# Odd mixer, set-up and cached rows of an eight-core trunk kernel: weights, passes, statistics and stores in another order

**Profile.** How to read it: one execution, slowest core, us unless ns; L and a number is a source line. 1 busy time by engine, 2 the same in 40 slices (tenths; PEclk the granted TensorE clock), 3 DMA queues, 4 the chain that set the end, 5 groups by cost and what they waited for, 6 DMA issues and landing times.

```text
span 1737.9 us, 30497 instructions; the slowest of 8 cores (1707.9 to 1737.9 us)
## 1 busy us (share of the span) xinstructions
PE 1522.8 (88%) x9240; PEld 808.0 (46%) x9341; DVE 982.8 (57%) x1760; ACT 829.3 (48%) x2050; POOL 276.3 (16%) x597
## 2 busy tenths in 40 slices
PE   4779777899999985799999889999889758999996
PEld 2445454444444431344444356664345324566542
DVE  7836775666634334856544667773233458677533
ACT  3465246755523334755531466662332357666411
POOL 3300011400012000400012420001210006000022
PEclk9879868999999997999999999999999879999998
DMA  9430125476710582186732465569028541767431
GB/s 160 72 60 1 38 50 156 85 122 116 128 25 1 141 179 53 28 152 119 129 110 98 116 124 110 110 110 30 5 70 183 116 104 17 145 110 134 2 58 50
DMA packets 57703, 157.09 MB, mean 90 GB/s; under 512 B 23355, under 2 KB 23611, under 8 KB 47977
## 3 DMA queue, kind: packets, MB, share of 16 engines
q0 software_dynamic: 17888, 93.89, 32.9%
q1 hardware_dynamic: 39657, 61.26, 15.4%
HBM read 231.43 MB, written 18.07 MB: 144 GB/s over the span
## 4 chain that ended last, share of the span: by engine, by line
PE 67%; DVE 10%; DMA 9%; issue 5%; ACT 3%; SPq 3%; POOL 2%; DVEq 0%; ACTq 0%; POOLq 0%
PE bank L980 18%; PE bank L985 17%; PE bank L1006 16%; DMA arena<-gsd 4%; PE bank L919 3%; PE bank L1216 2%; PE bank L1190 2%; SPq L1113 2%; PE bank L1195 2%; DMA gsd<-arena 2%; PE bank L1710 1%; DVE arena L829 1%; PE bank L759 1%; DMA arena<-c 1%; DMA cfs<-arena 1%
## 5 line engine op out<-in xcount | busy, mean ns | idle before, releaser
L980 PE MATMUL bank<-arena 128*128 128x512 bf16 (+2 forms) x1747 | 345.9, 340 | 7.5 <-DVE arena L1077 3.5
L985 PE MATMUL bank<-arena 128*128 128x512 bf16 (+2 forms) x1743 | 344.1, 339 | 0.9
L1006 PE MATMUL bank<-arena 128*128 128x512 bf16 (+1 forms) x1465 | 324.4, 380 | 1.8 <-issue 0.2
L1085 DVE SCALAR_TENSOR_TENSOR arena<-arena 128x512 f32<-128x512 f32 (+2 forms) x220 | 141.7, 644 | 187.6 <-ACT arena L1048 187.2
L980 PEld LDWEIGHTS bank<-arena 128*128 128x128 bf16 x1760 | 172.4, 99 | 143.4 <-issue 11.8
L985 PEld LDWEIGHTS bank<-arena 128*128 128x128 bf16 x1760 | 173.1, 98 | 136.5 <-issue 2.7
L1006 PEld LDWEIGHTS bank<-arena 128*128 128x128 bf16 (+1 forms) x1496 | 145.7, 98 | 174.8 <-issue 2.9
L797 DVE SCALAR_TENSOR_TENSOR arena<-arena,bank 128x512 f32<-128x512 f32 (+1 forms) x136 | 91.5, 685 | 226.2 <-PE bank L1006 208.9
L1043 ACT COPY arena<-bank 128x512 f32<-128x512 f32 (+2 forms) x220 | 110.5, 502 | 227.9 <-PE bank L980 227.9
L782 ACT ACTIVATE bank<-arena 128x512 f32<-128x512 f32 (+1 forms) x136 | 81.2, 597 | 231.9 <-DVE arena L797 229.4
L1048 ACT ACTIVATE arena<-bank,arena 128x512 f32<-128x512 f32 (+2 forms) x220 | 154.8, 704 | 0.0
(11 more groups left out here) (254 smaller groups left out, 1755.7 us busy)
## 6 DMA issues: line engine op xcount, KB each, us to landing
arena<-w_gu POOLq DMA_DIRECT2D x44, 1024.0 KB, 10.1
arena<-w_dn POOLq DMA_DIRECT2D x44, 512.0 KB, 12.5
arena<-gsd SPq DMA_DIRECT2D x48, 263.0 KB, 7.2
arena<-lngb SPq DMA_DIRECT2D x8, 1024.0 KB, 9.6
arena<-xp SPq DMA_DIRECT2D x16, 512.0 KB, 5.8
arena<-w_inc POOLq DMA_DIRECT2D x8, 1024.0 KB, 10.7
yp<-arena SPq DMA_DIRECT2D x16, 512.0 KB, 2.7
gsd<-arena SPq DMA_DIRECT2D x16, 263.5 KB, 6.8
```

What stands on the lines that cost most here:

```text
L980: ins = pe.matmul(gb[:, :n], sv[:, k, j * 128:(j + 1) * 128], XB[:, k, c0:c0 + n], start=k == 0, stop=k == 7)
L985: ins = pe.matmul(ub[:, :n], sv[:, k, 256 + j * 128:256 + (j + 1) * 128], XB[:, k, c0:c0 + n], start=k == 0, stop=k == 7)
L1006: ins = pe.matmul(bk, HID[:, k, c:c + n], WDN[:, k, h * 512:(h + 1) * 512], start=k == 0, stop=k == NH - 1)
L1085: dve.scalar_tensor_tensor(aa[:, :p], g[:, 1:1 + p], colP(fcw + NH + hj), aa[:, :p], ALU.mult, ALU.add).then_inc(*S.tap1(st, l, r))
```

**Starting point.**

| | before |
|---|---|
| median of 3 executions | 1734.22 us (1733.01 to 1738.26) |
| profiled execution | 1739.39 us |
| its span, slowest core (core 0) | 1737.9 us |
| spans of the 8 cores | 1707.9 to 1737.9 us |
| TensorE busy | 1522.8 us (88%) |
| VectorE busy | 982.8 us (57%) |
| ScalarE busy | 829.3 us (48%) |
| GpSimd busy | 276.3 us (16%) |
| mean granted TensorE clock, core 0 | 0.941 |
| chain that ended last: PE / DVE / DMA / issue / SyncE's queue | 67% / 10% / 9% / 5% / 3% |
| convolution matmuls (L1216), idle before them for copies (arena<-gsd) | 39.6 us, 5 times |

**Computes.**

```
def _odd_mixer(x, cache, w_in, conv_w, conv_b, ln_g, ln_b, w_out):
    z = x @ w_in                                       # 1024 -> 2048
    g = z[..., :D_C] * sigmoid(z[..., D_C:])
    h, new_cache = _causal_dwconv(g, cache, conv_w, conv_b)    # 31 taps, depthwise
    h = silu(_layer_norm(h, ln_g, ln_b))
    return h @ w_out, new_cache

def _conv_ffn(x, cache, w_gate, w_up, conv_w, conv_b, w_down):
    gate, new_cache = _causal_dwconv(x @ w_gate, cache, conv_w, conv_b)   # 3 taps
    return (silu(gate) * (x @ w_up)) @ w_down, new_cache

# even mixer, of which set-up builds B, C and Toeplitz matrices:
    u_a, u_b, v_b = split(x @ w_in)
    y_a, s_last = _s5(u_a, s0, ...)
    y_b = u_b * _spatial_gate(_layer_norm(v_b, ...), sgu_w, sgu_b)
```

**Modification.** Odd mixer: w_oc is issued when the four copies of channel block 7 have landed, not when the last pass of block 4 is done; the order of passes and of statistics is another; the square of the mean is taken by ScalarE; a Silu of one column is run twice ahead of its use. Set-up: two groups of copies stand ahead of the v norms. Cached FFN rows: their stores come one projection row earlier and ahead of the column stores and of the row copy, and the first two `ccc` loads follow them directly.

```diff
     PASSES = ([], [(0, 0), (0, 512), (1, 0), (1, 512), (2, 0), (2, 512)],
-              [(3, 0), (3, 512), (4, 0), (4, 512), (5, 0), (6, 0), (7, 0), (5, 512), (6, 512), (7, 512)])
+              [(3, 0), (3, 512), (4, 0), (4, 512), (5, 0), (6, 0), (5, 512), (6, 512), (7, 0), (7, 512)])
...
-        return ([[(k, t) for t in tl] for k in range(5)] + [[(k, tl[0])] for k in (5, 6, 7)]
-                + [[(k, t) for t in tl[1:]] for k in (5, 6, 7)])
+        first, later = [[(k, tl[0])] for k in range(8)], [[(k, t) for t in tl[1:]] for k in range(8)]
+        return ([[(k, t) for t in tl] for k in range(5)]
+                + [first[5], first[6], later[5], first[7], later[6], later[7]])
...
     def dve_var(dve, tag, n):
-        bm, be = bank((tag, "m"))[:, :n], bank((tag, "e"))[:, :n]
+        be = bank((tag, "e"))[:, :n]
         m2 = ln_bufs(tag, n)[0]
-        dve.wait_ge(*S.st_m[tag, 7])
-        dve.tensor_copy(m2, bm).then_inc(*S.ln_m2(tag, 0))
-        dve.wait_ge(*S.ln_m2[tag, 0])
-        dve.tensor_tensor(m2, m2, bm, ALU.mult).then_inc(*S.ln_m2(tag, 1))
-        dve.wait_ge(*S.ln_m2[tag, 1])
+        dve.wait_ge(*S.ln_m2[tag])
...
+    def act_m2(act, tag, n):
+        act.wait_ge(*S.st_m[tag, 7])
+        act.activation(ln_bufs(tag, n)[0], bank((tag, "m"))[:, :n], AF.Square).then_inc(*S.ln_m2(tag))
+
+    def act_warm_silu(act):
+        act.wait_ge(*S.half[0])
+        act.activation(SGN[:, 5:6], SGN[:, 4:5], AF.Silu).then_inc(*S.warm())
...
         def store_cfs(i):
-            if st == 1 and 1 <= i <= 3:
-                h0, cols = CF_COLS[i - 1]
+            if st == 1 and i <= 2:
+                h0, cols = CF_COLS[i]
...
     def sp_ffn(sp, st, l):
...
         if st == 1:
+            cfs = D["cfs"][l].rearrange("(s k) c -> s k c", k=2)
+            cfc = D["cfc"][l].rearrange("(s k) c -> s k c", k=2)
+            for i, (h0, cols) in enumerate(CF_COLS):
+                sp_store(sp, ("cfs", l), i, NS, cols, cfs[:, 1, h0 * 128:h0 * 128 + cols])
+            if l == 0:
+                sp_load_ccc(sp, (0, 1))
             sp.wait_ge(*S.cfp_col[l, NH - 1])
             for kk in range(2):
                 sp.dma_start(out=D["cfp"][l][kk].rearrange("(j p) -> p j", p=128), in_=CFP[:, :, kk],
                              allow_slow_non_contiguous=True).then_inc(*S.cf_out.dma(l, kk))
-            cfs = D["cfs"][l].rearrange("(s k) c -> s k c", k=2)
-            cfc = D["cfc"][l].rearrange("(s k) c -> s k c", k=2)
             sp.dma_start(out=cfs[:, 0, :], in_=cfc[:, 1, :]).then_inc(*S.cf_out.dma(l, 2))
-            for i, (h0, cols) in enumerate(CF_COLS):
-                sp_store(sp, ("cfs", l), i, NS, cols, cfs[:, 1, h0 * 128:h0 * 128 + cols])
             sp.wait_ge(*S.cf_out[l, 2])
...
     def pool_outc(pool, st):
-        pool.wait_ge(*S.conv_mm[st, 4, 512])
+        for j in range(4):
+            pool.wait_ge(*S["gs%d%d" % (7 % 3, j)][st, 7])
...
     def act_odd(act, st):
...
                 if gi == 2:
+                    if i == VAR_AT:
+                        for ct2 in range(4, 8):
+                            act.wait_ge(*S["gsd%d" % (ct2 % 3)][st, ct2])
+                        act_m2(act, tl[0][0], tl[0][2])
                     act_c_sq(act, st, cs[i])
         act_rs(act, tl[0][0], tl[0][2])
         for step in cs[len(PASSES[2]):]:
             act_c_sq(act, st, step)
+        for tag, c0, n, ti in tl[1:]:
+            act_m2(act, tag, n)
+        act_warm_silu(act)
...
         for tag, c0, n, ti in tl[1:]:
             act_rs(act, tag, n)
+        act_warm_silu(act)
...
     def dve_odd(dve, st):
...
                 for i, (ct, c0) in enumerate(PASSES[gi]):
+                    dve_c_rb(dve, st, cs[i])
                     if i == VAR_AT:
                         for ct2 in range(4, 8):
                             dve.wait_ge(*S["gsd%d" % (ct2 % 3)][st, ct2])
                         dve_var(dve, tl[0][0], tl[0][2])
-                    dve_c_rb(dve, st, cs[i])
...
     def sp_odd(sp, st):
         sp_gain(sp, (st, "mix", 1), (st, "ffn", 0))
         if st == 1:
-            for q in range(4):
-                sp_load(sp, ("ccc",), q, D["ccc"][q * 120:(q + 1) * 120, :], 120, 1024)
+            sp_load_ccc(sp, (2, 3))
...
     def pe_even(pe):
...
         pe_setup_bm(pe)
+        pe_setup_k(pe)
         pe_v(pe, 0, 1)
         pe_rowsum(pe)
-        pe_setup_k(pe)
...
     def act_even(act):
...
         act_ue(act, 0)
+        act_setup_bm(act)
         act_v_norm(act, 0, 0)
-        act_setup_bm(act)
+        act_setup_k(act)
         act_v(act, 0, 1)
-        act_setup_k(act)
         act_tables(act, 0)
```

More of the change, by code:

```diff
@@ L88 @@
     "vec_sample": ("sns0", "tq", "sns", "ya_s"),
-    "ln_vec": ("rb", "ln_m2", "ln_var", "ln_eps", "ln_sub", "hat"),
-    "ln_act": ("sq", "ln_log", "ln_rs"),
+    "ln_vec": ("rb", "ln_var", "ln_eps", "ln_sub", "hat"),
+    "ln_act": ("sq", "ln_m2", "ln_log", "ln_rs", "warm"),
     "ln_pe": ("st_m", "st_e"),
@@ L992, in store_cfs @@
         def store_cfs(i):
-            if st == 1 and 1 <= i <= 3:
-                h0, cols = CF_COLS[i - 1]
+            if st == 1 and i <= 2:
+                h0, cols = CF_COLS[i]
                 pe.wait_ge(*S.newg[l, NH - 1])
-                pe_store(pe, ("cfs", l), i - 1, NS, cols, lambda k: NEWG[:, h0 + k, :])
+                pe_store(pe, ("cfs", l), i, NS, cols, lambda k: NEWG[:, h0 + k, :])
         def half(bk, h, i, c, n):
@@ L1064, in store_cfs @@
         def store_cfs(i):
-            if st == 1 and 1 <= i <= 3:
-                act_store(act, ("cfs", l), i - 1, NS, CF_COLS[i - 1][1])
+            if st == 1 and i <= 2:
+                act_store(act, ("cfs", l), i, NS, CF_COLS[i][1])
         act_project(act, st, "ffn", l, store_cfs)
@@ L1099, in dve_ffn, with sp_load_ccc @@
         dve_project(dve, st, "ffn", l, lambda i: X32R[i], lambda i: dve.wait_ge(*S.aff[(st, "mix", l, i)]))
+    def sp_load_ccc(sp, parts):
+        for q in parts:
+            sp_load(sp, ("ccc",), q, D["ccc"][q * 120:(q + 1) * 120, :], 120, 1024)
     def sp_ffn(sp, st, l):
@@ L1256, in act_odd @@
         cs = c_stats(st)
+        tl = stage_tiles(st, "c", 1)
         r = 0
@@ L1290, in act_odd @@
                 if gi == 2:
+                    if i == VAR_AT:
+                        for ct2 in range(4, 8):
+                            act.wait_ge(*S["gsd%d" % (ct2 % 3)][st, ct2])
+                        act_m2(act, tl[0][0], tl[0][2])
                     act_c_sq(act, st, cs[i])
-        tl = stage_tiles(st, "c", 1)
         act_rs(act, tl[0][0], tl[0][2])
```

**Forecast.** The prediction took TensorE (88% busy) to bound the kernel, so only waits between its matmuls could shrink. Its terms, -34 - 2 + 2 + 6 - 12 - 7 = -47, took 1734 to 1687 us, range 1674 to 1703 us.

**After the run.** New time over old: 0.9733, so faster.

The kernel after takes 1686.31 us (median of 4 executions, 1685.47 to 1689.90) against 1733.62 us for the kernel before (4 executions, 1728.61 to 1738.26): the ratio is 0.9733, with a 95% interval of 0.9708 to 0.9757. The medians lie 47 us apart, and the ratio makes it 46 us (42 to 51). Ratios and intervals use only executions in which neither die ran slower than the other at a lower granted clock, while a median of times is over all of them.

A forecast was written before the change was run, and what follows sets the result against it.

The forecast's parts named there:

- The two convolution waits: Both odd mixers, before pass (7, 0): nearly all of TensorE's 17.65 and 16.66 us waits for block 7's copies go, -34 us.
- the lower clock behind them: Odd mixers: the first matmuls after each of the two waits, which run at the lower clock, give another -2 us.
- late weights: Odd mixers: w_oc blocks start later and may be waited for, above all in the second half, +6 us together.
- the four terms forecast for the odd mixers: Both odd mixers: -34 convolution waits, -2 first matmuls at the lower clock, +2 tail, +6 w_oc blocks starting later.
- The tail: Last pass to output projection: about 9.3 us, about 1 more in each half as first-tile statistics close later, +2 us.
- Cached rows: Second half: TensorE's 6.60 us FFN wait and 6.51 us wait for the first ccc load should both go, -12 us.
- Set-up: Set-up: waits of 4.72 us (BM copies) and 7.36 us (Toeplitz copies) shrink; ScalarE's tables and VectorE's chain keep part, -7 us.

The follow-up runs named there:

- the kernel in which no wait for w_oc is left: The kernel after, with SyncE's copy of the cached convolution rows issued only when both w_oc blocks have landed: 1679.76 us, ratio 0.9719 to the kernel before.

**Why the prediction was right, and where its sizes were off.**

The forecast was 1687 us (1674 to 1703), the time 1686.31 us.

The main cause of the gain is that the weight loads for the odd mixer's projection no longer run beside the shifted copies that its last convolution passes wait for. Before, the last copy of block 7 was issued together with three 1024 KB loads and TensorE stood still for 17.65 and 16.66 us. With that one edit alone (the loads issued once the copies have landed) the last copy landed in 7.0 us instead of the 22.5 us that it took before with the loads beside it, the waits were 1.54 and 1.76 us on the slowest core, and the kernel took 1706.28 us, ratio 0.981 (0.9752 to 0.9868), 23 to 43 us less. The two stages with these waits became 15.7 and 12.5 us shorter.

Point by point:

- The two convolution waits, forecast -34 us and -2 us for the lower clock behind them: right in size. The odd mixers' stages shrank by 17.0 us and 13.7 us in the median of the cores (18.7 and 13.5 us between the slowest cores), part of the price of the late weights already taken off the second. With the projection of half 2, 2.1 us longer, this makes -28.6 us, where the four terms forecast for the odd mixers add up to -34 - 2 + 2 + 6 = -28 us. Of the term for the lower clock, the 32 matmuls right behind each wait show 2.8 us: they took 3.23 and 3.35 us before and 1.91 us after. The forecast gave the credit to the moved loads and the new order of passes together. The runs part them: the new order of passes and statistics alone took 1726.97 us and left waits of 11.17 and 10.48 us; on top of the moved loads it is worth 1.3 us in the first half and no more than the spread of the stage in the second.
- The tail, forecast about +1 us in each half: 0.1 us in the first half and 0.9 us in the second. From the start of the last pass's matmuls to the projection in half 1 it was 672.14 to 683.36 us before and 652.06 to 663.43 us after, 11.2 against 11.4 us, on every core. In half 2 the late weights hide it in the kernel after; with the new order of passes and statistics alone the median of the cores went from 9.9 to 10.8 us. Closing the first tile's statistics one pass later was nearly paid back by the square on ScalarE and the table loaded early; the runs don't part these two.
- The late weights, forecast +6 us: right. None in half 1, and in half 2 TensorE waited 7.92 and 2.65 us on the slowest core (2.6 to 12.0 us together over the cores). Moving the 1856 KB copy of the cached convolution rows behind these loads took 5.7 us off the median of the cores, and the two loads then landed after 10.8 and 18.0 us instead of 17.9 and 23.7 us.
- Cached rows, forecast -12 us: right in mechanism, and the size depends on the core. In the median of the cores it was 8.5 us, in the mean about 11 us, and between the slowest cores 18.5 us (9.8 and 8.7). That part alone took 1721.67 us, ratio 0.9905, about 16 us less. The first of the two stages with these waits, the down projection, ran from 91.0 to 104.9 us over the cores before and from 90.1 to 90.3 us after: the change took away a spread, and a metric of the slowest core is paid for the worst of it.
- Set-up, forecast -7 us: this step was mis-sized. It measured 5.4 us (4.9 us alone, ratio 0.9954), of which 1 us may be the spread of the stage. The forecast said that ScalarE's tables and VectorE's chain would keep a part; it did not see that the chain itself would grow. With the Toeplitz copies earlier, GpSimd's clearing of TOEP came earlier too, beside a cast on VectorE that then took 5.43 us instead of 1.34 us; the second v statistics slipped, and TensorE waited 9.40 us for VectorE where it had waited 7.36 us for ScalarE. With the clearing put later the cast took 1.34 us, that wait 5.29 us, and the odd mixer started 4 us earlier.

By these medians the terms are -5.4 - 17.0 + 0.7 - 2.1 - 6.4 - 13.7 + 2.1 = -41.8 us, against 46 us measured for the slowest core. Medians of stages leave out what only some cores wait for: in the mean of the cores, where stages do add up, the spans of the profiled executions fell by 43.6 us. The rest is the spread of the cores, as the metric is the slowest: from the fastest to the slowest it was 30.0 us before (1737.9 - 1707.9) and 19.8 us after (1688.4 - 1668.6), and between the slowest cores of these two executions the difference is 49.5 us. So the sum of the forecast, 47 us, came out closer than its terms: the set-up gave less than forecast, the cached rows less in the median and more on the slowest core, and that these met is partly luck.

On the queues the Trainium skill, "DMA: Bandwidth & Descriptors", section "Queues, rings and completion order", says that each DMA engine takes packets in turn from the queues that have work for it. If so, a small transfer on one queue is stretched by large ones on another, and the copies had to get faster once they were alone. The runs agree: 7.0 us against 22.5 us for the same 262.8 KB.

**What to carry to other kernels.**

When a bulk load and a small transfer that an engine is about to wait for are issued at the same moment, hold the bulk load until the small one has landed, and look at what next shares the path with the bulk load. Reordering work to cover a slow transfer hides no more than the work's own length (two passes, 5 us of 17), so look first for what makes the transfer slow. When an engine off the critical path gets its work earlier, check which instruction of another engine that work now runs beside.

**What the runs showed of the hardware.**

- A cast on VectorE of 128x2048 from f32 to int32 took 1.23 to 1.34 us alone and 5.43 us beside a GpSimd clearing of 128x4096 bf16 that itself took 3.58 us. In the kernel after the clearing's record ends at 71.01 us (67.43 + 3.58) and the cast's at 72.09 us. The Trainium skill, "SBUF — State Buffer", section "Who interferes with whom", says that a cast in a two-port mode and a GpSimd instruction exclude each other for a whole instruction; the lengths agree (3.58 + 1.34 = 4.92 us, and 5.43 us measured). It also says that the one that is issued first gets the ports, while here the cast's record begins 0.77 us before the clearing's; GpSimd's spans are rough, so this stays open.
- The projection starts at the lower clock, and the wait for w_oc is not the reason. In the kernel after, stretches of half 2 (PE, PEld, DVE, ACT and POOL busy with counts, granted clock, DMA share, GB/s):

```profile
1355.00:1360.00 5.00, 1.07 (x6) 0.48 (x6) 4.08 (x10) 4.35 (x10) 0.00 (x0) 1.00 1.01 210
1360.00:1365.00 5.00, 0.60 (x3) 0.18 (x2) 5.00 (x12) 4.97 (x10) 0.00 (x0) 0.53 0.94 139
1365.00:1370.00 5.00, 1.48 (x4) 0.65 (x5) 3.00 (x8) 4.79 (x9) 0.00 (x0) 0.50 0.99 197
1370.00:1375.00 5.00, 2.35 (x6) 0.58 (x5) 1.94 (x5) 4.31 (x8) 0.00 (x0) 0.50 1.05 234
```

TensorE was busy for 1.07 us of the first stretch at a granted clock of 1.00. In the next one the mean is 0.53, so the clock fell to 0.50, 1.2 of 2.4 GHz, near its start, when the wait of 7.92 us for w_oc had hardly begun. The eight matmuls that follow this wait took 3.57 us where eight of this shape take 1.89 us elsewhere. But in the kernel in which no wait for w_oc is left, the first 47 matmuls of this projection still took 14.40 us, some 4 us more than at the full clock (an estimate: 16 of them take 3.62 us there, so 47 about 10.5 us). So this cost stands behind the short waits for the statistics ahead of the projection, and removing the wait for w_oc did not remove it. The DMA engines were busy all the while in the kernel after (shares of 0.94 to 1.05), with the weight loads and the copy of the cached convolution rows.
